# Two transformer blocks in float32 on one core: projections and values share one instruction block, and the first two weight chunks are multiplied group by group

**Profile.** How to read it: one execution, slowest core, us unless ns; L and a number is a source line. 1 busy time by engine, 2 the same in 40 slices (tenths; PEclk the granted TensorE clock), 3 DMA queues, 4 the chain that set the end, 5 groups by cost and what they waited for, 6 DMA issues and landing times. The chain is left out here.

```text
span 3419.2 us, 41824 instructions
## 1 busy us (share of the span) xinstructions
PE 2828.8 (83%) x14724; PEld 2088.3 (61%) x14724; DVE 1668.3 (49%) x3005; ACT 938.5 (27%) x1465; POOL 775.6 (23%) x357
## 2 busy tenths in 40 slices
PE   3996765993996856897696988999999787789997
PEld 2774344331776335333586677878888674678886
DVE  4897643234697664233661855373636215341113
ACT  3224423213212523111422733112122313132122
POOL 1330020110432010110131031232333210034443
PEclk9997886997998877898898999999999888699999
DMA  6530015973441003893351011141424220022322
GB/s 235 196 130 32 1 37 208 345 259 117 153 175 60 1 31 133 305 337 121 124 197 68 1 62 61 69 154 56 148 79 150 68 77 1 13 99 92 105 84 76
DMA packets 92210, 398.12 MB, mean 116 GB/s; under 512 B 16256, under 2 KB 17824, under 8 KB 70688
## 3 DMA queue, kind: packets, MB, share of 16 engines
q1 hardware_dynamic: 63248, 303.42, 24.9%
q0 software_dynamic: 28672, 92.30, 7.3%
q10 hardware_dynamic: 144, 0.52, 0.0%
HBM read 490.04 MB, written 23.59 MB: 150 GB/s over the span
## 5 line engine op out<-in xcount | busy, mean ns | idle before, releaser
L2262 DVE TENSOR_TENSOR ffn_silu<-ffn_silu,PS 128x512 f32<-128x512 f32 x66 | 37.6, 597 | 415.3 <-ACT ffn_silu L2244 415.3
L373 POOL TENSOR_TENSOR 22_w_part<-weights_raw,22_w_part 128x2048 fp32r<-128x2048 f32 (+2 forms) x44 | 146.6, 3335 | 406.4 <-ACT 22_w_part L336 406.4
L2004 PE MATMUL PS<-one_weights_more,13_h_tokens 128*64 128x512 f32 (+1 forms) x1024 | 230.8, 603 | 2.5 <-ACT 13_h_tokens L2056 1.7
L223 PE MATMUL PS<-one_mix_h_parts,3_w_part 128*128 128x512 f32 x384 | 160.3, 418 | 83.8 <-DVE one_mix_h_parts L477 83.8
L223 PE MATMUL PS<-ffn_h_parts,22_w_part 128*128 128x512 f32 (+1 forms) x640 | 203.7, 339 | 8.6 <-DVE ffn_out_t L1498 7.8
L224 PE MATMUL PS<-ffn_h_parts,22_w_part 128*128 128x512 f32 (+1 forms) x640 | 202.6, 338 | 0.0
L373 POOL TENSOR_TENSOR 36_w_part<-weights_raw,36_w_part 128x2048 fp32r<-128x2048 f32 (+2 forms) x36 | 149.1, 4144 | 213.3 <-ACT 36_w_part L336 213.3
L2004 PEld LDWEIGHTS PS<-one_weights_more,13_h_tokens 128*64 128x64 f32 x1024 | 78.4, 139 | 132.8 <-issue 126.9
L224 PE MATMUL PS<-one_mix_h_parts,3_w_part 128*128 128x512 f32 x384 | 153.8, 401 | 0.0
L2244 ACT ACTIVATE ffn_silu<-PS 128x512 f32<-128x512 f32 x66 | 32.4, 526 | 404.7 <-PE PS L228 378.4
L223 PEld LDWEIGHTS PS<-one_mix_h_parts,3_w_part 128*128 128x128 f32 x384 | 74.6, 194 | 107.0 <-ACT 3_w_part L336 84.6
(11 more groups left out here) (628 smaller groups left out, 7037.9 us busy)
## 6 DMA issues: line engine op xcount, KB each, us to landing
one_weights_more<-in_w_gu SPq DMA_DIRECT2D x128, 1024.0 KB, 10.0
one_weights_more<-in_w_down SPq DMA_DIRECT2D x64, 1024.0 KB, 9.1
weights_raw<-in_f_gu SPq DMA_DIRECT2D x44, 1024.0 KB, 4.9
one_values<-in_w_ada POOLq DMA_DIRECT2D x32, 1024.0 KB, 5.4
weights_raw<-in_w_proj SPq DMA_DIRECT2D x60, 512.0 KB, 3.7
ffn_shared<-in_w_ada POOLq DMA_DIRECT2D x24, 1024.0 KB, 6.7
weights_raw<-in_w_ada SPq DMA_DIRECT2D x32, 512.0 KB
17_mod_w<-in_w_ada POOLq DMA_DIRECT2D x8, 2048.0 KB, 9.1
```

Of the source, the lines that this page charges most:

```text
L223: nc.tensor.matmul(out, w[0], x[1], start=(j == 0), stop=False)
L373: self.nc.gpsimd.tensor_tensor(self.part[:, u, 1], self.raw[:, u], self.part[:, u, 0].bitcast(F32), ALU.subtract).then_inc(self.count["spl ...
L2004: mm = nc.tensor.matmul(M.PS[rows(h), 2 + i % 2, :], h_[:, i % 2, k, rows(h)], weights(i, h, k * 2 * FE), start=(k == 0), stop=(k == KD - 1))
L2262: ins = nc.vector.tensor_tensor(sl[:, u, off:off + nt], sl[:, u, off:off + nt], M.PS[:, 4 * u + 2 + a, 0:nt], ALU.mult)
```

**Old kernel.**

| | before |
|---|---|
| time, median of 3 runs | 3421.6 us (3407.72 to 3436.35) |
| the profiled execution | 3420.84 us, span 3419.2 us, granted TensorE clock 0.896 |
| TensorE busy (weight loads beside it) | 2828.8 us, 83% (2088.3 us) |
| VectorE busy | 1668.3 us, 49% |
| ScalarE busy | 938.5 us, 27% |
| GpSimd busy | 775.6 us, 23% |
| DMA | 398.12 MB, mean 116 GB/s |

**Task.**

```python
for l in range(DEPTH):                                  # first block, two layers
    h = x * (1.0 + sc_m) + sh_m
    mix = token_mixers(h, w_in[l], w_out[l], ...)       # h @ w_in ; mixers ; (...) @ w_out
    x = layer_norm(DEEPNORM_ALPHA * x + (1.0 + g_m) * mix, ln_mix_g[l], ln_mix_b[l])
    ...
# second block, layer 0 ("ab") and layer 1 ("cd")
h  = modulate(rmsnorm(x, norm_mix_w[i]), sh_m, sc_m)
hc = modulate(rmsnorm(ctx, norm_mix_w[i]), shc_m, scc_m)
y, y_c = ab_mixer(h, hc, ab_w_in[j], ab_w_out[j], ...)  # or cd_mixer
x = x + g_m * y
...
```

**Change tried.**

`proj1`, `project` and `project_values` become stages (`Proj1`, `Project`, `Values`) that run in one block through `run_stages`: features and values of each layer of the first block; features and values of ab; features, values and then keys of cd, which before stood in the order features, keys, values. The barriers between them go; waits on the earlier stage's PSUM banks and buffers take their place. `Proj1` and the output projections with `mix` split two weight chunks ahead of their input, and use `first_pair`: for each of the eight feature groups, TensorE multiplies both chunks as soon as that group is split. The low parts of these two chunks are made by VectorE in place of GpSimd. In ab the modulation that rides along is loaded in 16 pieces of 1 MB in place of 8 of 2 MB, two for each weight chunk. The diff, cut to its core (the old functions stand above; what is not shown of the new classes is their code, moved):

```diff
-    def highs(self, act, out, early=None, both=False):
-
-
-        if not self.before:
+    def highs(self, act, out, early=None, both=False, begun=0):
+
+
+        both = both or begun == 2
+        if not self.before and not begun:
             self.high(act, 0, 0, 1)
-        if both:
+        if both and not begun:
             self.high(act, 1, 1, 1)
         if early:
             early()
...
-    def first_pair(self, pe, terms, spans, done):
+    def first_pair(self, pe, terms, spans, done, apart=True):
 
 
         self.wait(pe, "high_done", 2)
         for a in range(spans):
             for k in range(KD):
-                pe.wait_ge(self.s[done], a * KD + k + 1)
+                pe.wait_ge(self.s[done], (a * KD if apart else 0) + k + 1)
                 for u in range(2):
                     for out, w, x in terms(u, a, k):
                         self.nc.tensor.matmul(out, w[0], x[1], start=(k == 0), stop=False)
...
+        def part(u, a, k):
+            return [(M.PS[:, u, :], blocks(halves(S.part[:, u]), k), tokens(hp, k, 0, T))]
+
+        S.open(pe)
+        S.first_pair(pe, part, 1, "h_done")
+        S.multiply(pe, chunk, rotate, 1, self.PAIRS, (self.PAIRS + 1, index), 1)
+
+    def gpsimd(self, pool):
+        self.R.load_first(pool)
+        self.S.lows(pool, self.R.load_next, self.MODS // 2, 2, False)
+
+    def scalar(self, act):
+        nc, M, s, B, S = self.nc, self.M, self.s, self.B, self.S
+        h, hp = M.hT, M.hR
+        act.sem_inc(s["psum_free"], 2)
+        S.high(act, 0, 0, 1)
+        S.high(act, 1, 1, 1)
+
+        def rounded(k):
+            act.wait_ge(s["h_f32"], k + 1)
+            nc.scalar.activation(hp[:, 0, k], h[:, k, :], ACT.Copy).then_inc(s["h_high"], 1)
+
+        for k in range(KD):
+            nc.scalar.activation(h[:, k, :], M.xT[:, k, 0:T], ACT.Identity,
+                                 bias=modcol(M, 0, k), scale=modcol(M, 1, k)).then_inc(s["h_f32"], 1)
+            if k:
+                rounded(k - 1)
+        rounded(KD - 1)
+
+        def copy(n, u):
+            S.wait(act, "used", n + 3)
+            nc.scalar.activation(at(B.PT, n, slice(None)), M.PS[:, u, :], ACT.Copy).then_inc(s["raw_done"], 1)
+            act.wait_ge(s["raw_done"], n + 1)
+            act.sem_inc(s["psum_free"], 1)
+
+        S.highs(act, copy, lambda: self.R.sigmoid(act), begun=2)
+
...
+    def vector(self, dve):
+        nc, M, s, B, R, MODS = self.nc, self.M, self.s, self.B, self.R, self.MODS
+        t1, t2, rope = self.t1, self.t2, self.rope
+        dve.sem_inc(s["turned"], 2)
+        for k in range(KD):
+            split_rows(nc, s, M.hR, k, M.hT[:, k, :], dve)
+        self.S.first_lows(dve)
+
+        dve.wait_ge(s["rope_in"], 16)
...
+    def room_free(self, eng):
+
+        eng.wait_ge(self.s["added"], self.MODS)
+
+    def banks_free(self, pe):
+        pe.wait_ge(self.s["iw_done"], 1)
+        pe.wait_ge(self.s["taken"], NH_I)
 
 
...
         if self.mix is not None:
-            pe.wait_ge(s["h_done"], KD)
+            def part(u, a, k):
+                (out, pairs), = terms(u, halves(S.part[:, u]), [k])[a:a + 1]
+                (w, x), = pairs
+                return [(out, w, x)]
+
+            S.first_pair(pe, part, NS, "h_done", False)
         if self.up:
             S.one(pe, first, 0, 0)
             S.one(pe, second, 1, 1)
-        S.multiply(pe, chunk, skip=1 if self.up else 0)
+        S.multiply(pe, chunk, skip=1 if self.up or self.mix is not None else 0)
         if self.sums:
             self.sums.add_gathered(pe)
...
@@ -1434,10 +1473,13 @@
             self.room_free(pool)
             R.load_first(pool)
         if not self.sums:
-            S.lows(pool, R.load_next if R else None)
+            S.lows(pool, R.load_next if R else None, first=self.mix is None)
             return
+        if self.mix is not None:
+            S.wait(pool, "split_done", 2)
         for n in range(KD):
-            S.low(pool, n, n % 2)
+            if n >= 2 or self.mix is None:
+                S.low(pool, n, n % 2)
             if R and n >= 2:
                 R.load_next(pool, n // 2, n % 2)
             if n >= 4:
@@ -1448,6 +1490,8 @@
     def scalar(self, act):
         nc, s, S, R = self.nc, self.s, self.S, self.ride
         if self.mix is not None:
+            S.high(act, 0, 0, 1)
+            S.high(act, 1, 1, 1)
             for k in range(KD):
                 nc.scalar.activation(self.src[:, 0, k], self.mix[:, k, :], ACT.Copy).then_inc(s["h_high"], 1)
 
...
         for n in range(KD):
-            if n or not S.before:
+            if n > 1 or self.mix is None and (n or not S.before):
@@ -1484,6 +1528,7 @@
         if self.mix is not None:
             for k in range(KD):
                 split_rows(nc, s, self.src, k, self.mix[:, k, :], dve)
+            S.first_lows(dve)
         if R:
             R.conditions(dve)
...
             with ExitStack() as inner:
                 M.hR = tensor(inner, "mix_h_parts", [P, 2, KD, T], F32R)
-                with M.nc.sbuf_tensor("hT_mix", [P, KD, T], F32) as M.hT:
-                    proj1(nc, M, A, l, B, value_weights(A, l))
-                project_values(nc, M, value_weights(A, l), N_V // VC, B.V, TT, out_weights(A, l), B)
+                M.hT = tensor(inner, "hT_mix", [P, KD, T])
+                scratch = SelectKeys.scratch(nc, M, inner)
+                first = Proj1(nc, M, A, l, B, inner, scratch)
+                run_stages(nc, [first, Values(nc, M, inner, value_weights(A, l), N_V // VC, B.V, TT, out_weights(A, l),
+                                              first, B, scratch)])
             B.mixT = tensor(ctx, "mixT", [P, KD, T])
             with ExitStack() as inner:
                 B.L = tensor(inner, "mixer_consts", [P, L_N])
...
+    def free(self, eng, n):
+        if self.R:
+            self.room_free(eng)
+        eng.wait_ge(self.s["psum_free"], n + 3)
+
+    def room_free(self, eng):
+        if self.R:
+            eng.wait_ge(self.s["added"], self.rides)
+
...
+    def gpsimd(self, pool):
+        R, S = self.R, self.S
+        if R:
+            R.load_first(pool)
+
+            def two(pool, i, u):
+                for v in range(2):
+                    R.load_next(pool, 2 * i + (u - 1), v)
+
+            pairs = (self.rides // 2 - 1) // 2
+            S.lows(pool, two, pairs + 1, 1, not self.H)
+            for n in range(2 * pairs + 1, self.rides // 2):
+                for v in range(2):
+                    R.load_next(pool, n, v)
+        else:
+            S.lows(pool, first=not self.H)
+
...
+        def behind(n, u, w, low_ready):
+            self.before.free(pe, self.before.N - 2 + u)
+            return products(nc, terms(u, w), low_ready)
+
+        S.open(pe)
+        if self.H:
+            S.first_pair(pe, first, len(self.spans), "h_done")
+        if self.before:
+            for u in range(2):
+                S.one(pe, behind, u, u)
+        S.multiply(pe, chunk, skip=1 if self.H or self.before else 0)
+
...
+        def chunk(n, u, w, low_ready):
+            if n >= 2:
+
+            def banks(odd, t):
+
+
+                if odd == 0 and K and n == 0 and t <= 2:
+                    self.before.free(pe, self.before.N - 2 + t // 2)
+                if odd == 0 and t == 0 and not K:
+                    self.before.free(pe, self.before.N - 2 + n)
+
+            if K and n == 1:
+                self.before.room_free(pe)
+            return multiply(u, w, low_ready, banks)
+
+        if K:
+            self.before.banks_free(pe)
+        elif self.before.H:
+            pe.wait_ge(self.before.s["h_done"], len(self.before.H.order))
+        for n in range(N):
+            if K and n + 1 < TT:
+                K.scores(pe, n + 1)
+            S.one(pe, chunk, n, n % 2)
+
+    def vector(self, dve):
+        if self.K:
+            self.K.choose(dve)
+
+    def scalar(self, act):
+        nc, M, s, S = self.nc, self.M, self.s, self.S
+        act.sem_inc(s["psum_free"], 2)
+
+        def copy(n, u):
+            S.wait(act, "used", n + 3)
+            src = M.PS[:, 4 * u:4 * u + self.tiles // 2, :].rearrange("p b (t v) -> p (b t) v", v=VC)
+            nc.scalar.activation(self.out[:, :, bass.ds(n * VC, VC)], src, ACT.Copy).then_inc(s["copied"], 1)
+            act.wait_ge(s["copied"], n + 1)
+            act.sem_inc(s["psum_free"], 1)
+
+        S.highs(act, copy, lambda: self.before.room_free(act))
...
@@ -2959,10 +3059,12 @@
         with ExitStack() as inner:
             M.hR = tensor(inner, "ab_h_parts", [P, 2, KD, TA], F32R)
             rms_stats(nc, M, TA)
-            ride = (modulation(A, DEPTH, 4), A["b_ada"][DEPTH], A["cond"][1], 2 * KD, 4, KD)
-            project(nc, M, proj_weights(A, DEPTH), 12, B.PT, [(0, T), (T, TC)], ab_v, ride=ride, parts=(4,),
-                    norm=(A["norm_mix"][0], both, 0, 1, B.V[:, 0:2].rearrange("p t (u v) -> p (t u) v", v=T)))
-            project_values(nc, M, ab_v, 1024 // VC, B.V, TA // P, ab_out)
```

(205 more changed lines are left out.)

145 lines of the change are left out of this document (72 added, 73 removed).

**Forecast.** Bounds in turn: ScalarE's passes at a projection's start, VectorE through the first block's middle, barrier and first weights at boundaries. Gains 6 + 6 + 6 + 6 + 0 = 24 us gave 3397 us, range 3374 to 3417.

**Effect.** The edit saved 0.92% of the run time.

| | before | after |
|---|---|---|
| time, median (lowest to highest) | 3424.3 us (3407.5 to 3436.4) | 3395.3 us (3381.7 to 3404.2) |
| ratio after / before, 95% interval | | 0.9908 [0.9895, 0.9922] |
| the profiled execution, its span | 3420.8 us, 3419.2 us | 3397.9 us, 3396.3 us |
| TensorE / VectorE / ScalarE / GpSimd busy | 2828.8 / 1668.3 / 938.5 / 775.6 us | 2831.7 / 1682.9 / 938.6 / 748.2 us |
| DMA | 398.12 MB | 398.20 MB |

The change makes the kernel 0.9% faster (12 executions of each): 29.0 us between the medians. The two profiled executions lie 22.9 us apart, and the engines do about the same work in both.

The account below looks back on a forecast made before the run.

Parts of the forecast that it names:

- Start of the projections: First block's projection start: of 10.0 us waiting for ScalarE's passes, 3 us come back in each of two layers, 6 us.
- Output projections: Start of the four output projections, which split with eight copies alone: 1.5 us each, four times, 6 us.
- Boundary of the first block: VectorE goes straight on to the next scores, so most of its idle 3.54 us returns: 3 us, twice, 6 us.
- cd: Boundaries of cd: of TensorE's 4.1 + 3.0 us idle, 6 us return, since next weights are split beforehand.
- ab: Boundary of ab: values still wait for the modulation, which slips some 5 us and eats the 4.9 us: 0.
- The way to slower: ab's modulation stalls 4.86 us on each of 14 later loads, 68 us against 24 gained: 3466 us.

**Why the total came out near the forecast, and where the steps did not.**

**The main cause.** The kernel became 0.9% faster (3424.3 to 3395.3 us) because four kinds of gap went away or shrank: 8.4 us at the start of the first block's two projections, 12.6 us in the rest of these two stages, 11.2 us at four output projections, and 10.8 us at the two boundaries of cd, 43.0 us together in the profiled executions. It did not become 1.3% faster because ab gave 12.4 us back, in one late load above all; and 7.7 us went to stages whose code did not change. 43.0 - 12.4 - 7.7 = 22.9 us, the difference of the two profiled spans (the medians differ by 29.0 us). The forecast sum was 24 us; that the total came so near it is luck, as terms that were too small and losses that it did not have cancelled. The group-by-group start and ab's loss were each tried in a run of their own. The boundaries of the first block and of cd were not: the 12.6 and 10.8 us for them are read from the two traces alone, and one run with GpSimd's low part held back bears on the first.

**Start of the projections: forecast 3 us a layer, measured 4.2. Right in kind, a little small.** TensorE's first product starts at 49.8 us instead of 56.6, but the low passes wait for the last group, so the second chunk leaves 5.5 us earlier, and 4.2 us are left at the choice of keys. With the group-by-group start alone the same step gained 4.9 and 4.2 us.

**Output projections: forecast 1.5 us each, measured 2.4, 2.4, 3.1 and 3.3.** The term had been scaled down from a term that was itself an estimate. The waits show the size: TensorE waits 2.3 us less for the split in three of them, 4.1 us less in the fourth. The kernel before with nothing but the group-by-group start gained 3.0, 2.4, 4.0 and 1.6 us there, and 0.5% in all (ratio 0.9948 [0.9931, 0.9965]).

**Boundary of the first block: forecast 3 us a layer, measured 6.1 and 6.5.** The forecast counted VectorE's idle 3.54 us ahead of the first scores, and those went; TensorE's eight products for these scores had taken 2.84 us behind the barrier, at a granted clock of 0.53, and take 1.56 us without it, at 1.00. But most of the 3.54 us was spent again: two additions that run beside a low part of GpSimd grew, one from 0.16 to 2.15 us and one from 1.87 to 2.52 us, so the first score of the boundary is read only 1.0 us earlier than the start of the projection had already made it. The forecast missed what stood behind that. Two score additions had taken 4.42 and 4.28 us, and a third 0.56 us for the same shape; the long ones lay beside GpSimd's low part of 9.65 us. Without the barrier the first half of that low part is over before the scores start, and one addition stays long, not two: 3.6 us more. The last 1.5 us of the 6.1 were not traced to a cause. (All these are times of the first layer.)

With that low part held back until the scores, and nothing else changed, both were long again (4.53 and 4.21 us), VectorE lost 2.4 and 2.6 us there, and the ratio went from 0.9908 to 0.9944 (more than these 5 us; the rest was not explained). The trace agrees with the Trainium skill, "SBUF — State Buffer", section "Who interferes with whom": a VectorE instruction with two inputs in SBUF contends with a GpSimd instruction that reads SBUF, and the later one waits for the whole of the other; one with a single SBUF input, outside the modes that use both ports, does not. The additions have two inputs in SBUF, and the one of 2.15 us ends at 226.37 us, where that low part ends at 226.35; the modulation sums, whose second input is in PSUM, kept their 1.22 us.

**cd: forecast 6 us of 7.1 us of idle time, measured 10.8.** Each gap also sets TensorE's clock back. Behind a gap of 2.99 us the first eight products of 512 columns start every 0.43 us, and the next ones every 0.23 us, at granted clocks of 0.54 and 1.00. So gaps of 3.0 and 4.1 us had cost 4.7 and 5.7 us against the steady step of chunks. Without them every chunk of values and keys comes at its steady step of 17.3 and 8.4 us. The half clock of 1.2 against 2.4 GHz behind a pause is in the Trainium skill, "TensorE: Matmul & The Clock Gate", section "What's actually happening"; the spacings of 0.43 and 0.23 us, nearly two to one, agree.

**ab: forecast 0, measured -12.4 us. This step failed.** The forecast weighed one piece of 1 MB against one load (about 5.3 us of sums for 5.4 us of load) and concluded that a small slip would only eat the boundary's 4.9 us. That balance was near the truth for the later pieces, whose stalls sum to 4.9 us. It left out the first loads. Two pieces are loaded ahead, not one as the forecast had it; the third is issued by GpSimd behind the low part of the fifth weight chunk, 16.7 us after the first sum, about as before (16.6 us). Two pieces of 2 MB gave VectorE 20.8 us of work (up to the idle time ahead of the third), two of 1 MB give 10.9 us. So a stall that was 4.86 us became 12.16 us: 9.9 us less work ahead, 2.8 us given back by a load that lands 6.3 us behind its issue, not 9.1. With twice as many pieces the sums took 101.6 us instead of 87.1, and TensorE then waited 9.3 us for the modulation ahead of the values.

Two runs show it. With ab's stages as before, barrier and all, and the rest changed, the kernel took 3377.3 us (ratio 0.9854 [0.9817, 0.9891]). With ab changed and its pieces from the third on issued one weight chunk earlier, so that the third and fourth come ahead of that low part, the stall was 2.50 us, the sums took 90.2 us, and the kernel took 3382.1 us (ratio 0.9876 [0.9843, 0.991], which overlaps 0.9908 [0.9895, 0.9922] of the changed kernel). In the traces the first gives back 12.5 us of ab and the second 9.6 us.

A second slip lay hidden behind the sums: GpSimd's low parts stand in its queue behind loads that wait for VectorE's sums, so TensorE's feature chunks wait for them three times (4.7 us together), and the last feature chunk leaves 95.7 us behind the first instead of 88.7. With the loads issued earlier that is 97.2 us, the values wait 0.4 us for the modulation instead of 9.3, and this slip is what is left of ab's loss.

**The way to slower** that the forecast named had the stall of 4.86 us on each of 14 loads, 68 us. It came on one load, larger, and the others stalled 0.16 to 2.28 us: VectorE's sums are about as long as a load, so a late start is paid once.

**Attention of the first block: not in the forecast, -3.2 us a layer.** It has the same instructions before and after. It took 47.5 us in both layers before and 50.7 us in both after, with a granted clock of 0.93 before and 0.84 after in the first layer. It is not settled that the change did that: the kernel with ab's load issued early, which has the changed first block, had 47.5 us in its first layer and 50.7 in its second, and so had the kernel before with the group-by-group start alone. In all six traces the time follows the granted clock: from the first scores to the last product it is 46.5 us at 0.94, 47.7 at 0.93, 49.6 to 49.7 at 0.84 and 50.9 at 0.80.

**What to carry to other kernels.**

When a barrier goes, count more than the idle time: look at which instructions ran beside each other behind it (here additions of 4.4 instead of 0.56 us) and at the clock that TensorE has after the gap (here 1.6 us more for each gap of 3 to 4 us). When a prefetch is cut into smaller pieces, keep the bytes ahead, not the number of pieces, and look where in an in-order queue the next load is issued: with half the bytes ahead a stall of 4.86 us became 12.16 us, and issuing the next loads one step earlier, the first of them ahead of the engine's own work, took it to 2.50 us. When a total comes out right, add up its terms anyway; here 43 us of gains hid 20 us of losses.

**What the runs showed of the hardware.**

One stage of cd behind the changed code (gated linear attention) has the same instructions in every kernel here, and its time follows TensorE's granted clock from one profiled execution to the next. Windows of the profile (from:to, us, busy us of TensorE and in the last two of its weight loads, VectorE, ScalarE and GpSimd too, granted clock as a share of full speed, DMA share, GB/s), for before, for the kernel with ab's loads issued early, and for the one with the group-by-group start alone (the changed kernel has 70.07 us at 0.61):

```profile
2904.27:2974.35 70.08, 54.26 (x260) 0.61 0.00 0
```

```profile
2871.61:2928.78 57.17, 40.51 (x260) 32.59 (x258) 25.71 (x28) 6.42 (x9) 0.00 (x0) 0.80 0.00 1
```

```profile
2890.43:2966.98 76.55, 60.40 (x260) 49.73 (x258) 25.71 (x28) 6.42 (x9) 0.00 (x0) 0.55 0.00 0
```

VectorE and ScalarE are busy for the same 25.71 and 6.42 us in the last two, and there is next to no DMA; TensorE takes 40.5 us at 0.80 and 60.4 us at 0.55 for the same 260 instructions. The stage differs by up to 19.4 us, nearly as much as the whole change brought. What decides its clock in an execution was not tried. A difference of some 10 us between two single profiled executions has to be read stage by stage for that reason, with stages of equal code as the measure.
